# The output matmuls of a DeltaNet scan: pairs kept together in one PSUM bank, in place of two grouped passes in two banks

## What was changed

The four products of the state with `q_dec` and the four of `vnew` with `qkm` are no longer two groups. For each direction and head the two that sum into the same place now follow each other. Direction 1 no longer has bank 3: both directions write bank 5, in columns 0 to 127 and 128 to 255. VectorE reads them from there.

```diff
-        def o_bank(d):
-
-            return (5, 3)[d]
-
...
                         for d in range(2):
                             tt = scan_tile(d, t)
                             dst = oT[:, w, tt * P:(tt + 1) * P]
-                            src = ps[:, o_bank(d), 0:P]
+                            src = ps[:, 5, d * P:(d + 1) * P]
                             if t % 2 == 0:
                                 last = vec.tensor_copy(dst, src)
...
                             tt = scan_tile(d, t)
                             for e in range(2):
                                 r = slice(e * HD, (e + 1) * HD)
-                                pe.matmul(ps[r, o_bank(d), 0:P], state[r, d, :], q_dec[r, d, tt * P:(tt + 1) * P],
-                                          start=True, stop=False)
-                        for d in range(2):
-                            tt = scan_tile(d, t)
-                            for e in range(2):
-                                r = slice(e * HD, (e + 1) * HD)
-                                ins = pe.matmul(ps[r, o_bank(d), 0:P], vnew[:, d, e, :],
-                                                qkm[:, 8 * d + 2 * tt + e, :], start=False, stop=True)
+                                out = ps[r, 5, d * P:(d + 1) * P]
+                                pe.matmul(out, state[r, d, :], q_dec[r, d, tt * P:(tt + 1) * P], start=True, stop=False)
+                                ins = pe.matmul(out, vnew[:, d, e, :], qkm[:, 8 * d + 2 * tt + e, :], start=False,
+                                                stop=True)
                         ins.then_inc(op.sem, 1)
```

## The program it belongs to

```python
def step(S, xs):
    u_n, w_n, qk_n, qd_n, kd_n, gl_n = xs
    v_new = u_n - jnp.einsum('bhcd,bhde->bhce', w_n, S)
    o_n = jnp.einsum('bhcd,bhde->bhce', qd_n, S) + jnp.einsum('bhcs,bhse->bhce', qk_n, v_new)
    S = S * gl_n[..., None, None] + jnp.einsum('bhcd,bhce->bhde', kd_n, v_new)
    return S, o_n

# bidir_delta
o_f, S_f = gated_delta_chunked(q, k, v, beta[0], g[0], S0_f)
o_b, S_b = gated_delta_chunked(flip(q), flip(k), flip(v), flip(beta[1]), flip(g[1]), S0_b)
return o_f + flip(o_b), S_f, S_b
```

## Baseline

| | |
|---|---|
| median of 3 runs | 2765.12 us (2764.0 to 2765.55) |
| profiled execution, its own time | 2764.0 us |
| its span in the trace | 2762.3 us |
| TensorE matmul busy | 2476.1 us (90%) |
| VectorE busy | 1415.1 us (51%) |
| ScalarE busy | 865.8 us (31%) |
| GpSimd busy | 382.1 us (14%) |
| chain that ended last | TensorE 68%, VectorE 11%, issue 10%, ScalarE 5%, GpSimd 4% |

### Its profile

How to read it: one execution, slowest core, us unless ns; L and a number is a source line. 1 busy time by engine, 2 the same in 40 slices (tenths; PEclk the granted TensorE clock), 3 DMA queues, 4 the chain that set the end, 5 groups by cost and what they waited for, 6 DMA issues and landing times.

```text
span 2762.3 us, 37154 instructions
## 1 busy us (share of the span) xinstructions
PE 2476.1 (90%) x13996; PEld 2096.0 (76%) x13996; DVE 1415.1 (51%) x2290; ACT 865.8 (31%) x1303; POOL 382.1 (14%) x372
## 2 busy tenths in 40 slices
PE   5999898989989898899989889999998877978988
PEld 4777676886669786677767678878797677978888
DVE  4777656513443435567776743332354445255444
ACT  1433211432431214242221143321324422135543
POOL 2000003001140411300000300001001234021001
PEclk9999999898989999999999999999998989899999
DMA  5455444211110115245555423323321101034444
GB/s 233 143 180 181 156 150 135 83 62 35 58 58 1 58 32 175 99 138 182 182 169 175 158 77 98 99 77 95 111 83 58 62 30 49 1 129 135 164 140 138
DMA packets 96458, 302.82 MB, mean 110 GB/s; under 512 B 10592, under 2 KB 17504, under 8 KB 95584
## 3 DMA queue, kind: packets, MB, share of 16 engines
q1 hardware_dynamic: 76912, 229.69, 25.3%
q0 software_dynamic: 18720, 69.21, 7.6%
q10 hardware_dynamic: 720, 2.44, 0.2%
HBM read 290.81 MB, written 10.49 MB: 109 GB/s over the span
## 4 chain that ended last, share of the span: by engine, by line
PE 68%; DVE 11%; issue 10%; ACT 5%; POOL 4%; DMA 0%; DVEq 0%; ACTq 0%; POOLq 0%
PE ps L1408 17%; PE ps L1409 15%; PE ps L1410 15%; PE ps L1685 3%; PE ps L1676 3%; DVE w_lo L983 3%; DVE ps L1017 3%; ACT w_hi L624 3%; PE ps L1692 2%; PE ps L1583 2%; POOL w_lo L523 1%; PE ps L1604 1%; PE ps L1515 1%; PE ps L1374 1%; PE ps L1526 1%
## 5 line engine op out<-in xcount | busy, mean ns | idle before, releaser
L1408 PE MATMUL ps<-h_hi,w_hi 128*128 128x512 f32 (+1 forms) x2000 | 749.3, 375 | 81.8 <-DVE w_lo L983 41.6
L1409 PE MATMUL ps<-h_lo,w_hi 128*128 128x512 f32 (+1 forms) x2000 | 727.6, 364 | 0.0
L1410 PE MATMUL ps<-h_hi,w_lo 128*128 128x512 f32 (+1 forms) x2000 | 726.5, 363 | 0.0
L983 DVE TENSOR_TENSOR w_lo<-raw,w_hi 128x1024 fp32r<-128x1024 f32 (+2 forms) x368 | 417.4, 1140 | 560.8 <-ACT w_hi L624 544.9
L624 ACT ACTIVATE w_hi<-raw 128x1024 fp32r<-128x1024 f32 (+2 forms) x416 | 404.2, 974 | 738.5 <-PE ps L1410 735.5
L1408 PEld LDWEIGHTS ps<-h_hi,w_hi 128*128 128x128 f32 x2000 | 385.5, 193 | 167.5 <-DVE w_lo L983 53.3
L1410 PEld LDWEIGHTS ps<-h_hi,w_lo 128*128 128x128 f32 x2000 | 385.5, 193 | 58.4
L1409 PEld LDWEIGHTS ps<-h_lo,w_hi 128*128 128x128 f32 x2000 | 386.3, 193 | 53.6
L1408 PE MATMUL ps<-a_hi,w_hi 128*128 128x512 f32 (+1 forms) x960 | 358.9, 374 | 74.0 <-DVE w_lo L983 48.6
L1409 PE MATMUL ps<-a_lo,w_hi 128*128 128x512 f32 (+1 forms) x960 | 353.4, 368 | 0.0
L1410 PE MATMUL ps<-a_hi,w_lo 128*128 128x512 f32 (+1 forms) x960 | 353.0, 368 | 0.0
(11 more groups left out here) (200 smaller groups left out, 2547.9 us busy)
## 6 DMA issues: line engine op xcount, KB each, us to landing
raw<-in_w_up SPq DMA_DIRECT2D x176, 512.0 KB, 4.1
ada<-in_w_ada_t POOLq DMA_DIRECT2D x128, 512.0 KB, 3.7
raw<-in_w_down SPq DMA_DIRECT2D x64, 384.0 KB, 3.2
raw<-in_w_gate SPq DMA_DIRECT2D x48, 512.0 KB, 3.7
raw<-in_w_down SPq DMA_DIRECT2D x64, 320.0 KB, 2.9
raw<-in_w_proj SPq DMA_DIRECT2D x32, 512.0 KB, 3.5
raw<-in_w_merge SPq DMA_DIRECT2D x16, 512.0 KB, 3.6
raw<-in_w_out SPq DMA_DIRECT2D x16, 512.0 KB, 3.4
```

The lines of the kernel that those rows point to most:

```text
L983: vec.tensor_tensor(w_lo[:, j % SPLIT, 0:cols], raw[:, j, 0:cols], w_hi[:, j % SPLIT, 0:cols].bitcast(F32), ALU.subtract).then_inc(s_lo, 1)
L1408: pe.matmul(out, wh, rows_hi[:, i, 0:n], start=first, stop=False)
L1409: pe.matmul(out, wh, rows_lo[:, i, 0:n], start=False, stop=False)
L1410: return pe.matmul(out, wl, rows_hi[:, i, 0:n], start=False, stop=last)
```

## Measured

Change in run time: +0.91%.

The kernel with the change takes 2790.17 us (median of 4 runs, 2789.26 to 2791.2), before 2765.2 us (4 runs). The ratio is 1.0091, with a 95% interval of 1.0077 to 1.0105: 25 us slower. The forecast was 2777 us in a range of 2765 to 2788 us; the direction was right, the time lies above the range.

A forecast was written before the change was run, and what follows sets the result against it. TensorE's stream of matmuls was taken as the bound: 1.1 plus 0.1 gives 1.2 us a step, 19 us in 16, 14 us in the 12 not hidden, taken as 12 us: 2777 us, range 2765 to 2788 us.

The forecast's parts named there:

- The border between the two shapes costs time each time: In each scan step, 64-row to 128-row weight changes idle the loads 0.18 us; six more cost 1.1 us a step.
- A half of one pair can still overlap the next, so I add only 0.1 us: Output products of a scan step: neighbours within a pair share a column half, lost overlap estimated at 0.1 us a step.
- Four steps were taken as hidden behind waits for GpSimd: Matmuls after a step wait for GpSimd's kd 4 times, 5.2 us in all; 12 steps and 14 us remain.
- 2 us more were taken off, as some borders may cost less: Over the scan steps, some borders may cost less, so 12 us was taken in place of 14 us.
- Both directions in one bank cost nothing: Output of the scan steps: sharing a bank costs nothing, as nothing else is written there meanwhile.
- The update of the state follows and adds nothing: In each scan step, the state update follows the matmuls and shifts with them, adding nothing more.
- The other side: Idle once at the first shape change, finer order overlaps fully: step 0.97 us, kernel 2765 or 2763 us; no separate chance.

## Looking back

### Why the forecast had the direction right and the size too small

**Main cause, shown.** The change makes TensorE switch seven times a step, in place of once, between 64-row weights (the state) and 128-row weights (vnew). Each such switch is called a border here. Products on either side of one don't run side by side, so each of the first seven of the eight products takes 0.36 us by itself, and a step 1.72 us more (3.12 us from its first output product to the next gate products, before 1.40). The kernel is 25 us slower (2790.17 against 2765.2 us), and the four scans of the trace are 24.6 us longer. With the order of the change, its bank and its pairs, but all products given 128 rows, so that no shape changes, the same 16 passes took 0.82 us, not 2.5, and the kernel took 2770.07 us. That is 5.6 us above the 2764.46 us of the kernel before in the same rounds. They don't lie in its steps at full clock, which were shorter than before (1.30 against 1.40 us); its fourth scan ran in part at half the clock and was 3.9 us longer, and 3.7 us more went between the second and the third scan. The Trainium skill, TensorEngine Tiling (Array Packing), section Key Properties, says that changing the tiling mode, and not just the tile, drains TensorE. The trace agrees: the loads sit idle for 0.17 us at each switch, with no wait of their own.

**The border between the two shapes costs time each time: right, and charged a little too high.** The forecast read 2.9 us of idle loads over 16 borders and charged six more at 0.18 us, 1.1 us a step. Runs with 3, 5 and 7 borders a step, and with 1 before, gave 1.37, 1.82, 2.53 and 1.07 us from the first output pass to the next group. The border alone costs about 0.14 us, an estimate from stretches between two borders (0.36 us with one product in a column half, 0.58 us with two), so 0.84 us for six.

**"A half of one pair can still overlap the next, so I add only 0.1 us": this step failed.** Products with 64 columns of weights take one of two column halves, and the two halves run side by side, but only within one shape. A product alone between two borders takes 0.36 us, and so do two in different halves. With the change no two of the eight products of a step run side by side any more, where before there were four times two, and four more at 0.22 us each are 0.88 us, not 0.1. With the border's 0.84 us that is 1.72 us, as the trace has it. The same two prices hold with other numbers of borders. With five borders, two more products follow where two ran side by side, which gives 4 x 0.14 + 2 x 0.22 = 1.00 us more than before, and the step took 1.00 us more. With three borders, no overlap is lost, which gives 0.28 us, and the step took 0.30 us more. Alternating the shapes with nearly all neighbours in different halves left it at 0.36 us a product and 2789.2 us; neighbours in the same half but in one shape cost nothing (1.08 us, 2764.92 us). It was never neighbourhood that mattered, only what stands between two borders.

**Four steps were taken as hidden behind waits for GpSimd: this step failed too.** The list of waits counts a wait of the weight loads and one of the passes apart, and the forecast took its 4 places for four steps. The lines of the kernel before show that there are two, the eighth step and the last:

```profile
1037.19 0.31 PEld L1742 LDWEIGHTS ps<-vnew,eg 128*64 128x64 f32 x8 [1.01 <-POOL eg L566]
1037.19 0.45 PE L1742 MATMUL ps<-vnew,eg 128*64 128x64 f32 x8 [0.77 <-POOL eg L566]
...
2445.49 0.32 PEld L1742 LDWEIGHTS ps<-vnew,eg 128*64 128x64 f32 x8 [1.83 <-POOL eg L566]
2445.49 0.45 PE L1742 MATMUL ps<-vnew,eg 128*64 128x64 f32 x8 [1.59 <-POOL eg L566]
```

The loads waited 2.84 us in all. From the first output product to the gate products the eighth step took 2.39 us before and takes 3.12 us now, the last 3.21 us in both. These two steps hid 2.7 us of the 27.5 us that 16 like steps would give, in place of the 5 us that the forecast took off for four (19 us to 14). That leaves 24.8 us, and the kernel is 25.0 us slower. That the two agree so well is in part luck, as what follows shows.

**2 us more were taken off, as some borders may cost less: this was wrong.** At full clock no border was cheaper than another: the step took 2.50 to 2.53 us to the next group wherever it didn't wait for GpSimd there.

The clock moved single steps both ways. In the trace the twelfth step of the changed kernel ran at about half of the full clock, and there each product takes 0.61 us, as in these lines of its timeline:

```profile
2348.48 0.29 PEld L1726 LDWEIGHTS ps<-q_dec,state 64*64 64x64 f32 x2 [0.33 <-issue]
...
2349.10 0.29 PEld L1727 LDWEIGHTS ps<-qkm,vnew 128*64 128x64 f32 x2 [0.33 <-issue]
```

From its first output pass to the next group this step takes 4.29 us, 1.76 us more than the 2.53 us at full clock; before, the third step of the same scan lost only 0.89 us in that way (1.96 us in place of 1.07). To the gate products, all 16 steps together are 26.6 us longer in the trace; the four scans, each up to the gate products behind it, are 24.6 us longer. Where the rest of the scans gave 2.0 us back was not looked into. Between and behind the scans, in code without a change, the two traces differ by +1.4, +3.5, -4.9 and -0.7 us, which nearly cancels.

**Both directions in one bank cost nothing: right.** The new order alone, with the two banks of before, took 2789.44 us, the change 2790.17 us.

**The update of the state follows and adds nothing: right.** From the start of the gate products behind a step to the end of the update it is 0.62 us (902.24 to 902.86), before 0.63 us (892.54 to 893.17).

**The other side, that the gap comes only once in a step:** refuted by the first step alone, which has a gap of 0.17 us at each of its seven borders.

### What to carry to other kernels

Count the borders between shapes of weights in a stream of small matmuls, and charge each with the measured gap and with all the overlap that it cuts: sort products by shape, and inside one shape leave their order as it suits. A product alone between two borders cost 0.36 us here, while two products, one for each column half, cost 0.22 us together inside a long stretch. A list of waits may count one wait twice, for the loads and for the passes; look at the lines before taking it for two steps. Where a change is worth less than 5 us in this kernel, judge it by the steps in the trace, as the clock between the scans moves by more than that.

### What the runs showed of the hardware that was not expected

- The two column halves work off their products in one shape without regard to each other. With the pairs of the change but one shape throughout, the program has state, vnew for the first head and then state, vnew for the second head. The trace starts two state products together, four loads in 0.20 us, and then two vnew products. After the change too, passes of the new-state group (901.65 us) start before the last vnew pass (901.81 us), which stands ahead of them in the program. The Trainium skill, TensorEngine Tiling (Array Packing), section Key Properties, says that different tiles can load weights and multiply in parallel; the trace agrees.
- The gap scales with the clock: 0.17 us of idle loads at a granted clock of 1.00 (2.4 GHz), 0.33 us in the slow step. A stretch goes from 0.36 to 0.61 us.
- Between the third and the fourth scan, after TensorE had been idle, the clock stayed at 0.50 (1.2 GHz) for 15 us of busy matmuls in the kernel before. With three borders a step it was back at 1.00 (2.4 GHz) in the 8 us after those in which the work resumed. There the trace is 5.6 us shorter, which is more than the two extra borders cost in the scans (4.0 us), and they don't show in the time: the kernel took 2761.78 us, before 2764.46 us, with single runs from 2756.97 to 2775.88 us. Why the clock came back sooner is not shown.
